# B's keys made during the preceding heads, and A's projection moved into B, in an eight-core decoder layer

## The diff under test

- The raw keys (latent times `w_ukv`) of B's first half are made in the two score buffers of A (`ps0`) during A's last heads, those of the second half during the last heads of the first. A buffer is taken when the exponentials have read its scores. ACT squares them into a tile of its own (`k_sq`), ahead of its copies of the last head's flips.
- Keys are flipped, copied out and waited for one head at a time (`key_flips_b`, `key_out_b`), through three buffers; scores of a head start when its own key is there.
- The rope columns are copied by POOL, once.
- A's output has a tile of its own, `y_a`. The sub-norm's DVE work is cut up: the three first operations ahead of B's first maximum, the seed and two Newton steps between heads of the first half, the rest at the start of the second. `project_a` and `joined_a` move from the first half into the second, between its scores and its halo; it waits for all four DVE key copies.
- In B the scores of the third head and the first head's flips now stand ahead of the halo flips.

```diff
             beside(0, 1)
+            pool.wait_ge(s("x_neg"), 2 * A_HEADS)
+            for pair in range(2):
+                G.tensor_copy(nkb[pair][:, :, :, B_NOPE:], kpe[:].unsqueeze(2).broadcast_to([P, TT, 2, B_ROPE]))\
+                 .then_inc(s("b_kpe"), 1)
...
+            def raw_b(half, pair):
+
+                if half == 0 and pair == 0:
+                    pe.wait_ge(s("ukv_in"), 64)
+                pe.wait_ge(s("x_probs"), (7, 11)[half] + pair)
+                w_k = w_ukv[:, 2 * half + pair, :].rearrange("p (h n) -> p h n", h=2)[:, :, 0:B_NOPE]
+                for tt in range(TT):
+                    ins = mm(halves[pair][:, tt * P:(tt + 1) * P], lat[:, tt * P:(tt + 1) * P], w_k, tt % 4 == 0, True)
+                ins.then_inc(s("b_raw"), 1)
...
+            def key_flips_b(half, j):
+
+                pe.wait_ge(s("b_nk"), 2 * half + j // 2 + 1)
+                if j == 1:
+                    pe.wait_ge(s("x_pT_hi"), 8 * half + 8)
+                elif j == 3:
+                    pe.wait_ge(s("b_k_dve"), 2 * half + 1)
+                if half == 0 and j == 0:
+                    pe.wait_ge(s("b_kpe"), 2)
+                for tt in range(TT):
+                    ins = flip((halves[0], halves[2], halves[1], halves[2])[j][0:B_QD, tt * P:(tt + 1) * P],
+                               nkb[j // 2][:, tt, j % 2, :])
+                ins.then_inc(s("b_kT"), 1)
+
+            def project_a():
+                pe.wait_ge(s("b_k_dve"), 4)
+                pe.wait_ge(s("n_f"), NORM_SUB + 1)
+                projected("a", y_a)
+                pe.wait_ge(s("ch_evac"), CHUNK_OF["pa", KC - 1] + 1)
+
...
+                if name == "a":
...
+                    values(0)
+                    scores(3)
+                    flips(2)
+                    values(1)
+                    raw_b(0, 0)
+                    values(2)
+                    raw_b(0, 1)
+                    flips(3)
+                    values(3)
+                else:
+                    for j in range(3):
+                        key_flips_b(half, j)
+                    if half == 0:
+                        norm_sums(NORM_SUB, sub_rs[:, 1, :], 4, cn("ones"), slot=sub_slot)
+                    scores(0)
+                    key_flips_b(half, 3)
+                    scores(1)
+                    if half:
+                        project_a()
+                    pe.wait_ge(s("packed"), half + 3)
+                    pe.wait_ge(s("b_k_dve"), 2 * half + 2)
+                    halo_scores()
+                    scores(2)
+                    pe.wait_ge(s("x_h_probs"), halo + 1)
+                    flips(0)
+                    halo_flips()
+                    scores(3)
+                    flips(1)
+                    values(0)
+                    flips(2)
+                    values(1)
+                    lifted(0)
+                    if half == 0:
+                        raw_b(1, 0)
+                        raw_b(1, 1)
+                    flips(3)
+                    values(2)
+                    lifted(1)
+                    values(3)
                     lifted(2)
                     lifted(3)
...
+            def key_out_b(half, j):
+                dve.wait_ge(s("b_kT"), 4 * half + j + 1)
+                V.tensor_scalar(kb[:, j, :], halves[2][0:B_QD], sm("g_bk", 0, B_QD), None, ALU.mult).then_inc(s("b_k_dve"), 1)
...
+            def sub_sums():
+
+                dve.wait_ge(s("n_ss"), NORM_SUB + 1)
+                a, keep = (v.rearrange("p (b n) -> p b n", b=2) for v in (sub_a, sub_keep))
+                step(V.tensor_scalar(keep, sub_slot, bound, None, ALU.is_le))
+                step(V.tensor_scalar(a, sub_slot, OVERFLOWS, 1.0 / P, ALU.min, ALU.mult))
+                V.tensor_scalar(a, a, epsilon, None, ALU.add).then_inc(s("n_ss_read"), 1)
+
+            def sub_seed():
+
+                dve.wait_ge(s("n_ss_read"), NORM_SUB + 1)
+                step(V.tensor_scalar(sub_h.bitcast(I32), sub_a.bitcast(I32), 1, None, ALU.logical_shift_right))
+                step(V.tensor_scalar(sub_y.bitcast(I32), sub_h.bitcast(I32), -1.0, RSQRT_MAGIC, ALU.mult, ALU.add))
+                newton(sub_a, sub_y, sub_h)
+
+            def sub_scaled():
+
+                newton(sub_a, sub_y, sub_h)
+                step(V.tensor_tensor(sub_y, sub_y, sub_keep, ALU.mult))
+                V.scalar_tensor_tensor(y_a[:], y_a[:], sm("g_sub"), sub_y.rearrange("p (c n) -> p c n", n=T), ALU.mult,
+                                       ALU.mult).then_inc(s("n_f"), 1)
...
                 maxima(0)
+                if name == "a":
...
+                else:
+                    key_out_b(half, 3)
+                    if half:
+                        joined_a()
+                    else:
+                        dve.wait_ge(s("mask_in"), 48)
+                    halo_maxima()
+                    mixed(0)
                     maxima(1)
+                    halo_mix()
+                    mixed(1)
+                    maxima(2)
+                    if half == 0:
+                        sub_seed()
+                    mixed(2)
+                    maxima(3)
+                    if half == 0:
+                        newton(sub_a, sub_y, sub_h)
+                    mixed(3)
+                    outputs(0)
+                    if half == 0:
+                        key_sums_b(1)
+                    outputs(1)
+                    if half == 0:
+                        key_norms_b(1)
                     outputs(2)
                     outputs(3)
...
+            key_sums_b(0)
+            key_norms_b(0)
             for half in range(2):
+                key_out_b(half, 1)
                 if half == 0:
+                    sub_sums()
                 else:
+                    sub_scaled()
                 attend("b", 4 + 4 * half, (0,), lambda n: mask[:], pat_h[:, 10:18],
-                       lambda n: y_f[64 * (n % 2):64 * (n % 2) + 64, 2 * half + n // 2, :], None if half else joined_a)
```

More of the change, by code:

```diff
@@ L853, in lifted @@
                        z[:, n % 2, :], True, True).then_inc(s("x_uv"), 1)
[L855 to L871, removed]
-                    scores(1)
[L873 to L888, removed]
+                def halo_scores():
+                    for c in range(0, S, 512):
+                        for h in range(4):
+                            ins = mm(ps[1][32 * h:32 * h + 32, c:c + 512], halo_q(h), k_rows(h, c), True, True)
+                    ins.then_inc(s("x_h_scores"), 1)
@@ L1263, in out @@
                     if name == "a":
[L1264 removed]
+                        A.activation(y_a[:, n, :], o, ACT.Copy).then_inc(s("x_out"), 1)
                     else:
@@ new lines, in key_norms_b @@
+            def key_norms_b(half):
+                a, it, y, h = (stat[:, i, :] for i in range(4))
+                step(V.tensor_scalar(a, a, 1.0 / B_NOPE, EPS, ALU.mult, ALU.add))
+                rsqrt_any(a, it, y, h)
+                if half:
+                    dve.wait_ge(s("b_kT"), 4)
+                for pair in range(2):
+                    raw_k = halves[pair].rearrange("p (t h n) -> p t h n", t=TT, h=2)
+                    V.tensor_tensor(nkb[pair][:, :, :, 0:B_NOPE], raw_k,
+                                    y[:, 16 * pair:16 * pair + 16].rearrange("p (t h) -> p t h", h=2).unsqueeze(3)
+                                    .broadcast_to([P, TT, 2, B_NOPE]), ALU.mult).then_inc(s("b_nk"), 1)
+                for tau in range(2):
+                    ins = pack(qbh, qb[:, 4 * half:4 * half + 4, :], 0, tau, 4, 32, slice(0, B_QD))
+                ins.then_inc(s("packed"), 1)
@@ L1814, in attend, with joined_a @@
+            def joined_a():
+                dve.wait_ge(s("sig"), 2)
+                for n in range(KC):
+                    chunk_by("pa", n, p_sums[:, n, :], sig[:, 0, n, :], ALU.mult)
+                V.tensor_tensor(merged[:], merged[:], p_sums[:], ALU.add).then_inc(s("merged"), 1)
+                dve.wait_ge(s("merged"), 1)
+            def attend(name, n0, maps, bias_of, pattern, y_of):
+                half = n0 // 4 - 1
                 per = len(maps)
@@ L1875, in attend, with halo_maxima @@
-                for n in range(4):
-                    if per == 2 and n + 1 < 4:
-                        maxima(n + 1)
-                        scaled(n + 1)
-                    if n + 1 < 4:
-                        mixed(n + 1)
-                    if per == 1 and n + 2 < 4:
-                        maxima(n + 2)
-                    if per == 1 and n >= 2:
-                        outputs(n - 2)
-                if per == 1:
+                def halo_maxima():
+                    dve.wait_ge(s("x_h_scores"), halo + 1)
+                    sc = ps[1][:, 0:S]
+                    step(V.tensor_tensor_reduce(out=sc, in0=sc, in1=h_bias[:], scale=1.0, scalar=-3.0e38, op0=ALU.add,
+                                                op1=ALU.max, accum_out=att[:, 35:36]))
```

(2 more changed lines are left out.)

226 lines of the change are left out of this document (108 added, 118 removed).

## What the kernel has to compute

```python
ya = diff_attention(...)       # A: 4 heads, two softmax maps each; p = p0 - lam * p1
    o = rms_norm(o, subln_g) * (1.0 - lambda_init)          # A's sub-norm, after the heads
yb = mla_attention(...)        # B: 8 heads on a shared latent of 128
    kv = (rms_norm(c_kv, kv_a_g) @ w_ukv).reshape(b, s, 8, 64 + 64)
    k_nope = rms_norm(kv[..., :64], kn_g)                   # a head's keys: 64 normed columns ...
    # ... and 32 rope columns that all heads share; scores = (q_nope k_nope + q_pe k_pe) * scale
yc = swa_sink_attention(...)   # C: windowed, done earlier
merged = sigmoid(ga) * (ya @ p_a) + sigmoid(gb) * (yb @ p_b) + sigmoid(gc) * (yc @ p_c)
x = x + merged @ w_o
x = x + conv_ffn(rms_norm(x, ln_ffn_g), w_up, conv_w, conv_b, w_down)
```

## Where the time went without the edit

| what | us |
|---|---|
| median of 3 runs | 620.12 (616.5 to 621.91) |
| the profiled execution | 617.76 |
| its span on the slowest core, core 3 | 615.9 (the others 601.9 to 612.3) |
| PE busy in that span | 517.6 (84%) |
| DVE, ACT, POOL busy | 295.3, 176.9, 34.6 |
| chain that ended last: PE, DVE, DMA, ACT | 71%, 15%, 6%, 4% |

### Profiler output for the unedited kernel

The page is one execution under the profiler, slowest core; times in us unless marked ns, Lnnn a source line. Parts: engine busy times, 40 slices in busy tenths (PEclk is TensorE's granted clock), DMA queues, the critical chain, the costliest instruction groups (busy, mean ns, idle before and its releaser), DMA issues.

```text
span 615.9 us, 8986 instructions; the slowest of 8 cores (601.9 to 615.9 us)
## 1 busy us (share of the span) xinstructions
PE 517.6 (84%) x3618; PEld 463.1 (75%) x3618; DVE 295.3 (48%) x737; ACT 176.9 (29%) x328; POOL 34.6 (6%) x37
## 2 busy tenths in 40 slices
PE   1467887997997899999796477957979999999995
PEld 1345677996997899999366445854769999999994
DVE  1645586311753753701773944364332454454554
ACT  0453124101243121210443201512501344344442
POOL 0300000003004020310300000000000000000000
PEclk9779999997898999999968768988898888888998
DMA  7962235575207020710101003000039999999300
GB/s 231 287 211 105 98 109 161 173 259 178 103 15 233 4 69 1 176 35 1 36 2 23 12 17 121 1 0 0 1 100 342 322 329 333 332 331 344 131 2 34
DMA packets 25413, 81.01 MB, mean 132 GB/s; under 512 B 2908, under 2 KB 6424, under 8 KB 24856
## 3 DMA queue, kind: packets, MB, share of 16 engines
q1 hardware_dynamic: 21920, 75.84, 37.5%
q10 hardware_dynamic: 2920, 3.50, 2.6%
q0 software_dynamic: 528, 1.07, 1.0%
HBM read 79.85 MB, written 0.54 MB: 131 GB/s over the span
## 4 chain that ended last, share of the span: by engine, by line
PE 71%; DVE 15%; DMA 6%; ACT 4%; issue 3%; SPq 1%; DVEq 0%; ACTq 0%
PE ps L534 67%; PE ps L543 4%; DMA xs<-in_xT 4%; DMA raw<-in_units 2%; DVE ps L1826 1%; SPq L404 1%; ACT probs_c L1081 1%; DVE kb L1941 1%; DVE xs L1464 1%; DVE ps L1860 1%; DVE w_lo L381 1%; ACT xs L1039 0%; SPq L409 0%; DVE rs L1538 0%; DVE att L1626 0%
## 5 line engine op out<-in xcount | busy, mean ns | idle before, releaser
L534 PE MATMUL ps<-w_hi,hT 128*128 128x256 f32 (+1 forms) x688 | 124.9, 284 | 3.2 <-DVE rs L1542 1.6
L534 PEld LDWEIGHTS ps<-w_hi,hT 128*128 128x128 f32 x688 | 107.8, 192 | 3.6 <-DVE qb L1690 1.8
L534 PE MATMUL ps<-w_lo,hT 128*128 128x256 f32 (+1 forms) x344 | 97.2, 283 | 0.0
L534 PEld LDWEIGHTS ps<-h_own,raw 128*128 128x128 f32 x544 | 68.7, 206 | 20.0 <-DMA raw<-in_units 11.5
L534 PE MATMUL ps<-h_own,raw 128*128 128x130 f32 x544 | 70.6, 292 | 14.0 <-DMA raw<-in_units 10.8
L534 PEld LDWEIGHTS ps<-w_lo,hT 128*128 128x128 f32 x344 | 66.1, 192 | 0.0
L534 PEld LDWEIGHTS ps<-hf,raw_y 128*128 128x128 f32 x384 | 48.9, 207 | 1.9 <-issue 1.2
L534 PE MATMUL ps<-hf,raw_y 128*128 128x130 f32 x384 | 49.2, 292 | 1.0 <-DVE hf L1962 1.0
L534 PE MATMUL ps<-w_hi,aT 128*128 128x512 f32 x88 | 35.6, 451 | 3.2 <-DVE aT L1975 3.2
L381 POOL TENSOR_TENSOR w_lo<-raw,w_hi 128x1024 fp32r<-128x1024 f32 (+1 forms) x10 | 21.9, 2204 | 231.3 <-ACT w_hi L996 231.3
L534 PEld LDWEIGHTS ps<-hf,raw_x 128*128 128x128 f32 x224 | 30.5, 216 | 0.6
(11 more groups left out here) (330 smaller groups left out, 800.4 us busy)
## 6 DMA issues: line engine op xcount, KB each, us to landing
raw<-in_units SPq DMA_DIRECT2D x66, 512.0 KB, 4.6
raw_y<-in_units SPq DMA_DIRECT2D x39, 512.0 KB, 18.3
raw_x<-in_units SPq DMA_DIRECT2D x25, 512.0 KB, 19.1
xs<-in_xT SPq DMA_DIRECT2D x4, 1024.0 KB, 19.3
wide<-tvec POOLq DMA_DIRECT2D x1, 1024.0 KB, 15.4
h_bias<-in_h_mask ACTq DMA_DIRECT2D x2, 512.0 KB
raw<-in_units SPq DMA_DIRECT2D x2, 384.0 KB, 3.7
raw<-in_units SPq DMA_DIRECT2D x2, 320.0 KB, 3.7
```

The costliest lines, as they stand in the source:

```text
L534: return pe.matmul(o, a, b, start=start, stop=stop, skip_group_check=True)
```

## A guess before measuring

PE was taken as nearest to a bound, losing time to gaps and the lower clock. Starting B's projection at 421.2 instead of 451.07 takes 29.9 off 617.76: 587.9, plus 2.36 for the median, 590.2 us; range 581 to 601.

## Measured

Change in run time: -5.3%.

The changed kernel takes **588.4 us** (median of 10, 582.9 to 611.3), against 618.7 before (median of 10). The ratio is 0.9466, 95% interval 0.9413 to 0.952. The forecast was 590.0, from 581 to 601. The profiled execution took 582.4, where the sum made against the profiled execution gave 587.9.

What follows compares the result with a forecast made beforehand.

Steps and rivals of the forecast that it cites:

- What bounds the kernel: A's halo scores to B's projection: PE nearest to a bound, losing 36.3 us idle and time at the lower clock.
- A's last heads and the key chain: Raw keys fill A's 3.94 us gap, done at 329.3; key flips start 6.3 later, at 335.6; rope copies cost 0.
- The clock's price of the key flips: B's first half: three heads of key flips at the lower clock, 1.83 us each, 5.5 in all.
- signs of being wrong: Listed trace signs, among them key flips at 1.8 us per head in both halves and B scores at 3.5 throughout.
- The halo part: Both halves of B: halo flips 3.21 and 3.58 us, the following scores 3.5 each, all at the lower clock.
- The sub-norm hidden beside other work: B's first half: two Newton steps on DVE ahead of two mixes cost PE 0; without cover, 5.3 us.
- The new wait: B's second half: A's projection waits 2.2 us for DVE's key copy, with everything on PE behind it.
- Queues: Weight fetches of B's projection, issued at about 390, land in 4.6 us each, hidden before 421.
- The sum: Stretch to B's projection: 29.9 us off, giving 587.9 for the profiled execution and 590.2 for the median.
- the rival in which the clock never drops: Five pieces priced at the lower clock take half: 9.7 us more gain, 580.5 in all; chance 0.06.
- The rival of the dense cores: Denser B on eight cores held at granted clock 0.81: 14.6 us more, 604.8 in all; chance 0.05.

Runs made afterwards that it cites:

- run with the filled wait: Changed kernel with raw keys back behind the last values, plus six unused matmuls in each wait before key flips; stretch 131.1 us, against 119.75 for the changed kernel.
- run with the sub-norm's end earlier: Changed kernel with the sub-norm's last Newton step and two closing multiplies moved into B's first half; stretch 118.7 us, repeated at 115.6 beside the changed kernel's 120.0.

## Afterwards

### Why the prediction was right, and where it was not

*What bounds the kernel* held: the time came from waits of PE on DVE and from the clock, and every microsecond saved in the stretch came off the end.

*A's last heads and the key chain* held. Counted from the halo scores, the raw keys are done after 31.2 us (forecast 31.4) and the key flips start after 37.5 (37.7). The two rope copies took 1.63, inside the bounds of 0 to 2.9, and cost nothing.

*The clock's price of the key flips* is the term that was mis-sized. I took 5.5 us behind an idle 2.3, from rows behind an idle 6.3. They took 2.83, on six of eight cores; on the other two 4.27 and 4.49. First scores came after 41.1 us, not 44.4. The run with the filled wait shows why the price could not be carried over: it belongs to the idle time, not to the flips. I should have asked how much idle time was left, and not only whether there was any. Key flips at 1.8 a head were among my own signs of being wrong; on core 3 they took 0.94 in both halves.

*The halo part* was half right. The halo flips took 2.58 and 2.48 instead of 3.21 and 3.58, the scores behind them 3.76 instead of 3.5, and the flips after those 1.92 instead of 1.0. The low clock comes somewhat later than I had put it, and lasts through the second head's flips.

*The sub-norm hidden beside other work* held: no flips waited for a mix behind a Newton step, and undoing it cost 7.9.

*The new wait* held: 2.37 against 2.2, ended by DVE's key copy, and 0.16 once DVE's work ahead of it was moved.

*Queues* held: B's projection at 415.64 waits for no weights.

*The sum.* The stretch gained 33.5 on core 3 where I had 29.9: 2.7 from the key flips, 1.7 from the halo flips, less 0.5 and 1.8 for the scores and flips behind them, and 1.5 in small pieces. So misses of both signs stand in the sum and cancel in part. The profiled execution lies between the forecast and the rival in which the clock never drops (580.5). That the median lies within 2 us of the forecast is in part luck: the profiled execution is 5.5 below the sum made for it, of which the stretch explains 3.6, and the other 1.9 lie outside it.

*The rival of the dense cores* did not come in the profiled execution, but my argument against it was weak. I put the 0.81 of the earlier trace rows down to DMA traffic. Core 3 of the run with the filled wait shows that clock without any:

```profile
400.00:404.00 4.00, 4.00 (x9) 1.74 (x8) 3.56 (x14) 0.00 (x0) 0.00 (x0) 0.81 0.00 0
```

### What to carry to other kernels

Price a wait of the matmul engine as its length plus what the engine then does at half the clock; closing a wait of 6 us was worth 2 to 2.5 us more than its length here. A price read behind a long wait does not hold behind a short one, so take the row whose idle time is nearest. And before extra work is left where an engine idles on average, look whose turn it is in the queue: five DVE operations and a maximum ahead of one key copy made the only new wait, and moving the five by a few lines removed it.

### What the runs showed of the hardware

In the run with the filled wait cores 2 to 5 held a granted clock of 0.81 up to about 318 us and again from about 356 us on, also where the DMA share was 0.00, with pieces at 0.50 between. Cores 0, 1, 6 and 7 did the same work at 1.00 outside their pieces at 0.50; their stretches took 129 to 133, the others 138 to 140. Read in steps of a quarter of a microsecond, from 400 to 404 us on core 3, the clock is 0.81 in each, so this is a level of its own beside 1.2 and 2.4 GHz, and not a mix of the two. The Trainium skill (TensorE: Matmul & The Clock Gate, Seeing it yourself) has a limit of 13/16 for a whole die once three of its cores run dense matmuls. The level agrees; that it took two cores of each die does not agree with a whole die. In the repetition of the run with the sub-norm's end earlier it took two cores alone, 4 and 5, for some 150 us of the projections and the feed-forward part.

Waits of 2.4 to 2.6 us brought the lower clock on some cores and not on others. Behind the 2.58 ahead of the first key flips the clock fell on two cores of eight, and behind the 2.37 ahead of A's projection on three (9.08 us instead of 7.43), in one and the same execution.
